# A hybrid HGRN2 and Mamba-2 step with experts on one core: squares gathered before their product, 64-row sample products, and states decayed in the order of use

## The chip, the cores and the metric

The kernel runs on one core of a Trainium2 chip. The metric is the device time of the whole program in microseconds; lower is better.

## The reference, cut to what matters

One layer is applied to 256 prompt tokens and to 32 sample tokens (8 sequences of 4) with the same weights. In the kernel they are one matrix of T = 288 rows.

```python
q, fr, iv, g, z, xbc, dt, gate_a, gate_b = split(x @ w_in)
# HGRN2: 8 heads of 128 x 128 state
o, s_hg_new = hgrn2_recurrence(silu(q), 1 - f, iv, log f, s_hg)
out_a = (rms_norm(o, per head) * sigmoid(g)) @ hg_proj
# Mamba-2: 32 heads of 64 channels, 4 groups, state 128
x, B, C = split(silu(causal_conv(xbc)))
dt = softplus(dt + dt_bias); acum = cumsum(dt * a)
w[t, s] = (C_t . B_s) * exp(acum_t - acum_s) * dt_s      # s <= t
y = w @ x + (C h0) * exp(acum) + d_skip * x
y = rms_norm(y * silu(z), per group of 512 channels) @ ssd_proj
x = layer_norm(ALPHA * x + (sigmoid(gate_a) * out_a + sigmoid(gate_b) * y) @ w_out)
# then the best 4 of 32 experts for each token (SwiGLU, 1024 wide), and a second layer norm
```

The outputs are both groups' rows and the new HGRN, SSM and convolution states.

## The kernel before, in words

Everything is written for the engines by hand: each has its own instruction stream, and semaphores order them. There is no planner; the order in the text is the order of execution on each engine. All weights are fp32 and come in through SyncE's queue.

A first block transposes x, projects and convolves the x, B and C columns, and takes the first forget-gate columns. The second block holds the rest, in these stages on TensorE:

- **dt products and scores** (lines 1778 to 1801): `project(0)`, then some twenty small products that give the running sums A of dt times a, in PSUM banks 4, 5 and 6, then C B for four groups, each as 256, 128 and 32 columns. `project(i)` (line 1746) is one of the 56 filler projections: 8 matmuls of 128 x 288 columns from a ring of two 2 MB weight chunks, into one PSUM bank, copied out by ScalarE's `evacuate(i)`. The filler before 34 all use bank 7, so each waits for the copy of the one before. `rows_of(c, t)` (line 1758) is a filler with tokens as output rows, often cut in two halves.
- **x to token rows** (lines 1804 to 1816): 15 steps of four transposes. VectorE weights the first twelve by dt, and from the fifth on each step waits for VectorE's operation four steps back.
- **sample states** (lines 1818 to 1849): for each of 8 sequences the SSM state is transposed, read with C, decayed on GpSimd (L928), updated and stored.
- **the pair loop** (lines 1855 to 1903), i from 0 to 18: iteration i spreads A of two heads over the partitions (L1861) and adds the causal mask (L1862); ScalarE takes the exponentials (L1088 to L1090), VectorE multiplies with the scores (L1380). Two iterations later TensorE forms y of that pair: the state's part from `yint` through a 32-row product (L1872), two prompt parts (L1875, L1877), the sample part (L1879). VectorE adds the skip term (L1387) and gates with z (L1390). One iteration later ScalarE squares (L1096), and TensorE sums the squares over partitions with a ones matrix, accumulating the four pairs of a group in bank 6 (L1886); VectorE reads each group (L1396). A filler ends each iteration.
- **HGRN chunks** (lines 1905 to 2011): k transposed (L1914), scores (L1923), final SSM states (L1939), sums of chunks, a chain of states on VectorE (L1447 to L1450), outputs, and for the samples a read of the loaded states `Sb` (L2009, L2011). GpSimd weights x for the final states at the start of this stage (L939).
- **HGRN sample states** (lines 2013 to 2051): GpSimd masks v (L943) and decays `Sb` in four pieces (L948); for each piece TensorE forms a state sum (L2021), and VectorE adds it (L1484). Then o is transposed by heads (L2046, L2048) and scaled on ScalarE into `onT` (L1163). Fillers stand between.
- **branches**: ssd_proj (L2062), hg_proj (L2075), w_out (L2088), router.
- **experts** (lines 2219 on): 32 blocks of 64 token slots. A block needs 6 pieces of 2 MB. SyncE loads them (L816) into 9 buffers and for each waits until the matmuls (L2243, L2248) have used the piece nine before.

The queue order on SyncE around the change is: store of the HGRN states (L799, waits for the four adds of L1484), ssd_proj pieces 0 and 1 (L807), then the reload of x and the vectors.

Of the kernel before, what the change touches and what calls it, by code (L numbers as in the profile page):

```python
# [21 lines left out]
P = 128  # L22
# [67 lines left out]
def build(nc, x_prompt, x_sample, state_hgrn, state_ssm, state_conv, hg_lower_bounds, w_in, hg_norm_w, hg_proj,  # L90
# [24 lines left out]
    with ctx:  # L115
# [354 lines left out]
        neg = at("neg", 102, [P, SC], BF16)  # L470
# [3 lines left out]
        yint = at("yint", 88, [P, GW])  # L474
        sq = [at(f"sq{i}", kb, [P, T]) for i, kb in enumerate((90, 151.25))]
# [89 lines left out]
        r_ss = S("pair_squares_summed")  # L565
# [31 lines left out]
        h_nc = S("o_transposed_copied")  # L597
        g_s, g_b = S("ssd_branch_ready"), S("ssd_branch_gated")
# [147 lines left out]
        with nc.Block() as block:  # L746
# [159 lines left out]
            def _(pool):  # L906
                g = nc.gpsimd
                pstep.on(pool)
                g.memset(cbm[:, :, 3 * P:SC], 0.0).then_inc(q_cz, 1)
# [10 lines left out]
                for cols in (slice(0, P), slice(2 * P, 3 * P)):  # L920
                    pstep(g.tensor_scalar(neg[:, cols], tri[:], -1.0, 1e30, ALU.add, ALU.mult))
                g.tensor_scalar(neg[0:32, 3 * P:SC], smask[:], -1.0, 1e30, ALU.add, ALU.mult).then_inc(q_neg, 1)
# [10 lines left out]
                for w in wbuf:  # L933
                    g.memset(w[:, 3 * P:SC], 0.0).then_inc(r_wz, 1)
# [10 lines left out]
                for half in range(2):  # L945
                    for c in range(2):
# [46 lines left out]
            def _(act):  # L993
# [30 lines left out]
                evacuate(0)  # L1024
                act.wait_ge(q_A, 1)
# [7 lines left out]
                for g in range(SG):  # L1033
                    act.wait_ge(q_cb, g + 1)
                    a.copy(cbm[:, g, 0:3 * P], ps[:, g, 0:3 * P])
                    a.copy(cbm[0:32, g, 3 * P:SC], ps[0:32, g, 3 * P:SC]).then_inc(q_cm, 1)
                for i in range(1, 4):
                    evacuate(i)
# [41 lines left out]
                for i in range(NPAIR + 3):  # L1080
                    if i < NPAIR:
# [3 lines left out]
                        for n in (2 * i, 2 * i + 1):  # L1085
                            act.wait_ge(r_ab, n + 1)
                            w, e = wbuf[n % WB], ps[:, n % 4, :]
                            a.activation(w[:, 0:2 * P], e[:, 0:2 * P], ACT.Exp, bias=nav[:, 0, n:n + 1])  # L1088
                            a.activation(w[:, 2 * P:3 * P], e[:, 2 * P:3 * P], ACT.Exp, bias=nav[:, 1, n:n + 1])
                            a.activation(w[0:32, 3 * P:SC], e[0:32, 3 * P:SC], ACT.Exp, bias=nav[0:32, 2, n:n + 1]).then_inc(r_e, 1)  # L1090
# [16 lines left out]
                act.wait_ge(r_rs, SG)  # L1107
# [1200 lines left out]
```

## Time and profile before

| | us |
|---|---|
| median of 3 runs | 1597.84 (1595.46 to 1598.42) |
| the profiled execution | 1600.48 |
| its span, first to last instruction | 1598.8 |
| TensorE busy | 1515.0 (95%) |
| VectorE, ScalarE, GpSimd busy | 457.7, 282.5, 108.7 |

The span is one execution's; the terms below are taken from it. A busy TensorE isn't TensorE at its peak: matmuls are pipelined and their ends are modelled, so durations of a stage are read from one start to the next. From about 680 us on the stage is that of the experts; all before is the layer's mixer and the router.

### The profile page before, as it was taken

The numbers are of one execution on the slowest core, as the hardware profiler recorded it, in microseconds if no ns is written. First come the engines' busy times: TensorE is split into PE (matmuls) and PEld (weight loads), VectorE is DVE, ScalarE is ACT, GpSimd is POOL, SyncE is SP. The second block draws the span as 40 slices with busy tenths as digits, with TensorE's granted clock in tenths as the row PEclk, the third lists the DMA queues.
The fourth block names the chain that finished last, engine by engine and source line by source line (L and its number), as shares of the span: only waits on it lengthen the run. The fifth ranks groups of instructions, "written<-read, shape, count | busy, mean of one in ns | idle before, by whom it ended". The sixth has DMA issues, their size and how long they took to land.

```text
span 1598.8 us, 21164 instructions
## 1 busy us (share of the span) xinstructions
PE 1515.0 (95%) x8360; PEld 775.5 (49%) x8361; DVE 457.7 (29%) x895; ACT 282.5 (18%) x649; POOL 108.7 (7%) x104
## 2 busy tenths in 40 slices
PE   9999999989999999899999999999999999899896
PEld 7777777645566776433333333333333333333332
DVE  3552454336442014612211211121122122121123
ACT  1222435333121000510111101010010010110102
POOL 1001221001040150200000000000000000000000
PEclk9998999999999999999999999999999999999999
DMA  6345485213526865599999999999999999999995
GB/s 201 114 150 166 156 249 176 104 55 106 185 79 189 263 255 214 220 427 427 428 427 429 428 428 428 429 428 428 429 428 428 429 428 428 429 428 428 429 428 238
DMA packets 102855, 501.19 MB, mean 313 GB/s; under 512 B 7223, under 2 KB 43615, under 8 KB 78079
## 3 DMA queue, kind: packets, MB, share of 16 engines
q1 hardware_dynamic: 100938, 499.37, 78.0%
q10 hardware_dynamic: 1864, 1.08, 0.2%
q8 instruction: 38, 0.62, 0.2%
q14 instruction: 15, 0.12, 0.0%
HBM read 484.76 MB, written 15.67 MB: 313 GB/s over the span
## 4 chain that ended last, share of the span: by engine, by line
PE 56%; DMA 26%; DVE 4%; ACT 3%; POOL 1%; issue 1%; DVEq 0%; SPq 0%; ACTq 0%
DMA wGU<-in_w_gu 25%; PE ps L2243 15%; PE ps L1755 10%; PE ps L2248 10%; PE ps L1768 4%; PE ps L2062 3%; PE ps L2075 2%; PE ps L2088 2%; PE ps L2201 1%; PE ps L2182 1%; POOL Sb L948 1%; DMA ringS<-in_ssd_proj 1%; DVE up L1656 1%; DVE up L1658 1%; DVE act_values L1659 1%; PE ps L1830 1%
## 5 line engine op out<-in xcount | busy, mean ns | idle before, releaser
L2243 PE MATMUL ps<-wGU,xe 128*64 128x512 f32 x2048 | 454.7, 594 | 33.9 <-DMA wGU<-in_w_gu 33.2
L2243 PEld LDWEIGHTS ps<-wGU,xe 128*64 128x64 f32 x2048 | 143.7, 137 | 326.2 <-issue 257.3
L2248 PE MATMUL ps<-wD,aT 128*64 128x512 f32 x1024 | 226.8, 595 | 6.3 <-ACT aT L1240 6.3
L1755 PE MATMUL ps<-xT,ring 128*128 128x288 f32 x704 | 182.6, 415 | 2.1 <-PEq L199 2.1
L1755 PEld LDWEIGHTS ps<-xT,ring 128*128 128x128 f32 x704 | 133.4, 193 | 43.4 <-issue 4.8
L2248 PEld LDWEIGHTS ps<-wD,aT 128*64 128x64 f32 x1024 | 70.6, 137 | 140.4 <-issue 128.0
L1656 DVE TENSOR_SCALAR up<-ps 128x512 f32<-128x512 f32 x32 | 22.1, 692 | 378.8 <-PE ps L2223 378.8
L1234 ACT ACTIVATE sg<-ps 128x512 f32<-128x512 f32 x32 | 19.1, 597 | 536.9 <-PE ps L2223 536.9
L1662 DVE COPY ysb<-ps 64x512 f32<-64x512 f32 x32 | 22.2, 694 | 282.3 <-PE ps L2252 282.3
L391 PE MATMUL ps<-xT,ring 128*128 128x288 f32 x320 | 78.1, 407 | 0.0
L391 PEld LDWEIGHTS ps<-xT,ring 128*128 128x128 f32 x320 | 60.6, 190 | 17.1 <-issue 0.5
L2062 PE MATMUL ps<-ynT,ringS 128*128 128x288 f32 x256 | 62.5, 406 | 0.3 <-DMA ringS<-in_ssd_proj 0.3
L2201 PE MATMUL ps<-ysb,gT 128*128 128x512 f32 x128 | 59.4, 606 | 0.0
L1768 PE MATMUL ps<-ring,xT 128*128 128x512 f32 x128 | 58.8, 606 | 0.0
L1245 ACT COPY ysb<-ps 64x512 f32<-64x512 f32 x32 | 18.5, 579 | 221.1 <-PE ps L2252 221.1
L2062 PEld LDWEIGHTS ps<-ynT,ringS 128*128 128x128 f32 x256 | 48.6, 190 | 14.1 <-DMA ringS<-in_ssd_proj 0.8
L2167 PE MATMUL ps<-hp,psel 128*64 128x512 bf16 x396 | 48.6, 379 | 0.2 <-DVE hp L1618 0.2
L1639 DVE TENSOR_TENSOR yacc<-yacc,ps 128x512 f32<-128x512 f32 x60 | 41.3, 688 | 25.2 <-PE ps L2201 25.2
L2201 PEld LDWEIGHTS ps<-ysb,gT 128*128 128x128 f32 x128 | 22.9, 189 | 35.1 <-issue 35.1
L1380 DVE TENSOR_TENSOR wbuf<-wbuf,cbm 128x416 f32<-128x416 f32 x32 | 19.0, 593 | 64.5 <-ACT wbuf L1090 64.5
L1768 PEld LDWEIGHTS ps<-ring,xT 128*128 128x128 f32 x128 | 24.4, 195 | 26.3 <-issue 25.1
L928 POOL TENSOR_TENSOR hst<-hst,dec 128x2048 f32<-128x2048 f32 x8 | 29.2, 3652 | 95.3 <-PE ps L1830 95.3
(480 smaller groups left out, 1418.0 us busy)
## 6 DMA issues: line engine op xcount, KB each, us to landing
wGU<-in_w_gu SPq DMA_DIRECT2D x128, 2048.0 KB, 37.2
wD<-in_w_down SPq DMA_DIRECT2D x64, 2048.0 KB, 37.1
ring<-in_w_in SPq DMA_DIRECT2D x21, 2048.0 KB, 8.9
out<-hst SPq DMA_DIRECT2D x8, 1024.0 KB, 5.8
ringS<-in_ssd_proj SPq DMA_DIRECT2D x4, 2048.0 KB, 12.5
out<-Sb SPq DMA_DIRECT2D x2, 2048.0 KB
ring<-in_hg_proj SPq DMA_DIRECT2D x2, 2048.0 KB, 8.4
ring<-in_w_out SPq DMA_DIRECT2D x2, 2048.0 KB, 9.0
```

Source lines behind the costliest of these rows:

```text
L391: last = m.matmul(ps[:, 4 + mt, 0:T], ring[n][:, k, mt * P:(mt + 1) * P], xT[:, k, :], start=(k == 0), stop=(k == KD - 1))
L1639: v.tensor_tensor(y, y, p, ALU.add).then_inc(m_sa, 1)
L1656: dstep(v.tensor_scalar(up[:], ps[:, B_U, :], LIMIT + 1.0, 1.0 - LIMIT, ALU.min, ALU.max))
L1755: last = m.matmul(ps[:, b, 0:T], ring[c % 2][:, k, n * P:(n + 1) * P], xT[:, k, :], start=(k == 0), stop=(k == KD - 1))
L1768: last = m.matmul(ps[:, b, :], xT[:, k, t0:t0 + rows], ring[c % 2][:, k, :], start=(k == 0), stop=(k == KD - 1))
L2062: last = m.matmul(ps[:, 7 - c % 2, 0:T], ringS[n % 2][:, k, (c % 2) * P:(c % 2) * P + P], ynT[:, k, :], start=(k == 0), stop=(k == XT_ - 1))
L2075: last = m.matmul(ps[:, 4 + c % 2, 0:T], ring[n][:, k, (c % 4) * P:(c % 4) * P + P], onT[:, k, :], start=(k == 0), stop=(k == HH - 1))
L2088: last = m.matmul(ps[:, b, :], mT[:, k, t0:t0 + rows], ring[n][:, k, :], start=(k == 0), stop=(k == KD - 1))
L2167: last = m.matmul(ps[half[h], B_X, :], psel[:, t, :], hp0[t][:, i, CW * h:CW * h + CW], start=False, stop=(t == 1 and i == 2))
L2201: return m.matmul(ps[:, bank, :], gT[:, t * P:(t + 1) * P], ysb[j % 2][:], start=True, stop=True)
L2243: last = m.matmul(ps[half[h], bank, :], xe[:, f, hx, :], wgu[n][:, k, col + CW * h:col + CW * h + CW], start=(i == 0 and k == 0), stop=False)
L2248: last = m.matmul(ps[half[h], B_Y, :], aT[:, k, i - 4, :], wdn[n][:, k, CW * h:CW * h + CW], start=(i == 4 and k == 0), stop=False)
```

## The change

The 416 columns that hold a head's weights are reordered (samples first, then the second prompt block, then the first), so that the sample part can be a product over 64 rows: 32 rows of x and 32 rows of the state's part, whose weights are a fixed identity. The mask product shrinks to 288 columns. The state's part is written into spare rows of `xdt` instead of `yint`. Squares of a group are added up on VectorE, and one ones product a group follows, the last one behind the HGRN scores. `project(1)` moves between the small dt products, `project(2)` behind the scores, `project(3)` behind the sixth transpose step. GpSimd decays the four `Sb` pieces in the order in which they are used, and VectorE waits for one of them at a time. The sample rows of o are transposed by two full transposes and scaled on VectorE.

```diff
-        neg = at("neg", 102, [P, SC], BF16)
+        neg = at("neg", 102, [P, T], BF16)
-        yint = at("yint", 88, [P, GW])
-        sq = [at(f"sq{i}", kb, [P, T]) for i, kb in enumerate((90, 151.25))]
+        sqa = [at(f"sqa{i}", 88 + 1.125 * i, [P, T]) for i in range(2)]
+        sq = [at(f"sq{i}", kb, [P, T]) for i, kb in enumerate((90.25, 151.25))]
...
+        def gathered(k):
+
+            return 3 * (k // 4) + k % 4
...
 # GpSimd
-                g.memset(cbm[:, :, 3 * P:SC], 0.0).then_inc(q_cz, 1)
+                pstep(g.memset(cbm[:, :, 0:32], 0.0))
+                g.tensor_copy(cbm[32:64, :, 0:32], ident[32:64, 32:64].unsqueeze(1).broadcast_to([32, SG, 32])).then_inc(q_cz, 1)
+                pool.wait_ge(q_cz, 1)
...
-                    g.memset(w[:, 3 * P:SC], 0.0).then_inc(r_wz, 1)
+                    g.memset(w[:, 0:32], 1.0).then_inc(r_wz, 1)
...
-                for half in range(2):
-                    for c in range(2):
+                for c in range(2):
+                    for half in range(2):
                         s = Sb[half][:, :, 4 * c:4 * c + 4, :]
...
 # ScalarE
                 evacuate(0)
+                evacuate(1)
                 act.wait_ge(q_A, 1)
...
-                for i in range(1, 4):
+                for i in range(2, 4):
                     evacuate(i)
...
                         act.wait_ge(r_z, k + 1)
-                        if k >= 2:
-                            act.wait_ge(r_ss, k - 1)
-                        a.activation(sq[k % 2][:], ynT[:, k, :], ACT.Square).then_inc(r_sq, 1)
+                        if k % 4 == 0 and k >= 8:
+
+                            act.wait_ge(r_ss, k // 4 - 1)
+                        if k % 4 and k > 4:
+
+                            act.wait_ge(r_sa, gathered(k - 4 if k % 4 == 2 else k - 2))
+                        elif k == 3:
+                            act.wait_ge(r_sa, gathered(1))
+                        a.activation(sqa[k // 4 % 2][:] if k % 4 == 0 else sq[k % 2][:], ynT[:, k, :], ACT.Square).then_inc(r_sq, 1)
...
-                act.wait_ge(r_rs, SG)
-                a.activation(rsb, rsb, ACT.Sqrt).then_inc(r_rt, 1)
                 for j in range(4):
                     act.wait_ge(h_kt, j + 1)
                     a.copy(kpt[:, j // 2, 512 * (j % 2):512 * (j % 2) + 512], ps[:, j, :]).then_inc(h_kc, 1)
+                act.wait_ge(r_rs, SG)
+                a.activation(rsb, rsb, ACT.Sqrt).then_inc(r_rt, 1)
...
-                    a.activation(onT[:, h, :], ps[:, h % 4, 0:T], ACT.Copy, scale=hgw[:, h:h + 1]).then_inc(h_nc, 1)
+                    a.activation(onT[:, h, 0:SEQ], ps[:, h % 4, 0:SEQ], ACT.Copy, scale=hgw[:, h:h + 1]).then_inc(h_nc, 1)
...
 # VectorE
-                v.tensor_tensor(yint[:]..., ps[:, 6, :]..., eA[:]..., ALU.mult).then_inc(r_yi, 1)
+                for q in range(SG):
+                    last = v.tensor_tensor(xdt[32:64, 2, GW * q:GW * q + GW]..., ps[bands[q], 6, :]..., eA[bands[q], :]..., ALU.mult)
+                last.then_inc(r_yi, 1)
...
-                for i in range(NPAIR + 3):
+                for i in range(NPAIR + 5):
...
-                    k = i - 3
+                    k = i - 4
+                    if 0 <= k < NPAIR and k % 4:
+
+                        a = sqa[k // 4 % 2]
+                        dve.wait_ge(r_sq, k + 1)
+                        if k > 1:
+                            dve.wait_ge(r_sa, gathered(k) - 1)
+                        v.tensor_tensor(a[:], a[:], sq[k % 2][:], ALU.add).then_inc(r_sa, 1)
+                    k = i - 5
                     if k >= 0 and k % 4 == 3:
 
-                        dve.wait_ge(r_ss, k + 1)
+                        dve.wait_ge(r_ss, k // 4 + 1)
...
-                    dve.wait_ge(h_sd, 4)
+                    dve.wait_ge(h_sd, j + 1)
...
+                dve.wait_ge(h_ot, 1)
+                for c in range(2):
+                    v.tensor_tensor(onT[:, 4 * c:4 * c + 4, SEQ:T], ps[:, 4, P * c:P * c + P]..., hgw[:, 4 * c:4 * c + 4]..., ALU.mult).then_inc(h_os, 1)
...
 # TensorE
+                project(1)
                 m.matmul(ps[0:32, 5, 0:P], d0, tri[:], start=True, stop=True)
...
-                project(1)
+                project(2)
                 for j in range(15):
...
-                    if j in (3, 7):
-                        project(2 + j // 4)
+                    if j == 5:
+                        project(3)
...
+                def squares_of(g):
+
+                    if g > 0:
+                        pe.wait_ge(r_rs, g)
+                    pe.wait_ge(r_sa, 3 * g + 3)
+                    m.matmul(ps[:, 6, 0:T], ones[:], sqa[g % 2][:], start=True, stop=True).then_inc(r_ss, 1)
...
-                            m.matmul(ps[:, n % 4, 0:SC], identb[:], neg[:], start=False, stop=True).then_inc(r_ab, 1)
+                            m.matmul(ps[:, n % 4, 0:T], identb[:], neg[:], start=False, stop=True).then_inc(r_ab, 1)
...
-                        m.matmul(y[:, 2 * P:T], yint[band, (k % 4) * P:(k % 4 + 1) * P], ident[band, band], start=True, stop=False,
-                                 tile_position=(32 * (k // 4), 0))
                         for p, w, x in half:
-                            m.matmul(y[p, 0:2 * P], xdt[:, 0, x], w[:, 0:2 * P], start=False, stop=False)
+                            m.matmul(y[p, 2 * P:T], xdt[0:64, 2, x], w[0:64, 0:32], start=True, stop=False)
                         for p, w, x in half:
-                            m.matmul(y[p, P:2 * P], xdt[:, 1, x], w[:, 2 * P:3 * P], start=False, stop=False)
+                            m.matmul(y[p, 0:2 * P], xdt[:, 0, x], w[:, T - P:SC], start=False, stop=False)
                         for p, w, x in half:
-                            last = m.matmul(y[p, 2 * P:T], xdt[0:32, 2, x], w[0:32, 3 * P:SC], start=False, stop=True)
+                            last = m.matmul(y[p, P:2 * P], xdt[:, 1, x], w[:, 32:T - P], start=False, stop=True)
...
-                    if i >= 3:
-                        k = i - 3
-                        if k % 4 == 0 and k > 0:
-                            pe.wait_ge(r_rs, k // 4)
-                        pe.wait_ge(r_sq, k + 1)
-                        m.matmul(ps[:, 6, 0:T], ones[:], sq[k % 2][:], start=(k % 4 == 0), stop=(k % 4 == 3)).then_inc(r_ss, 1)
+                    k = i - 5
+                    if k in (3, 7, 11):
+                        squares_of(k // 4)
...
                     last.then_inc(h_sc, 1)
+                squares_of(3)
                 rows_of(10, 0, first=False)
...
+                pe.wait_ge(r_rs, SG)
                 rows_of(10, 1, final=False)
...
                 project(I_GA + 7)
+                project(I_GB)
                 state_sum(1)
-                project(I_GB)
+                project(I_GB + 1)
                 state_sum(2)
-                project(I_GB + 1)
+                pe.wait_ge(h_n, 3)
+                for c in range(2):
+                    last = m.transpose(ps[:, 4, P * c:P * c + P], ots[:, c, :], ident[:])
+                last.then_inc(h_ot, 1)
+                project(I_GB + 2)
                 state_sum(3)
-                project(I_GB + 2)
                 project(I_GB + 3)
-                pe.wait_ge(h_n, 3)
                 pe.wait_ge(h_sa, 4)
...
                     for t in range(2):
-                        m.transpose(ps[:, h % 4, P * t:P * t + P], otok[:, t, h * P:(h + 1) * P], ident[:])
-                    band = bands[h % 4]
-                    m.matmul(ps[:, h % 4, SEQ:T], ots[band, h // 4, :], ident[band, band], start=True, stop=True,
-                             tile_position=(32 * (h % 4), 0)).then_inc(h_nt, 1)
+                        last = m.transpose(ps[:, h % 4, P * t:P * t + P], otok[:, t, h * P:(h + 1) * P], ident[:])
+                    last.then_inc(h_nt, 1)
...
                 pe.wait_ge(h_oc, 5)
+                pe.wait_ge(h_os, 2)
```

The tiles of A (`ax`), the score copies and the causal mask are filled in the new column order; they keep their sizes but for the mask. Where a row of the diff would run long, "..." inside it stands for an unchanged rearrangement.

## Rows read from the trace of the kernel before

**Rows 1.** Busy time by stretch, expert stage: stretch, length, engines' busy time, granted clock, DMA share, GB/s.

```profile
700.00:1000.00 300.00, 295.85 (x1487) 110.66 (x1483) 60.15 (x135) 35.11 (x66) 0.00 (x0) 1.00 1.01 428
```

**Rows 2.** Waits in total, SyncE and TensorE: us, times, longest.

```profile
SPq L816 <- PE ps L2243: 429.2, 123, 7.2
...
PE ps L1886 <- ACT sq L1096: 9.2, 14, 2.0
```

**Rows 3.** Chain of waits from 120 us on: start, us, what.

```profile
137.95 1.15 PE ps L1799 x2
...
145.25 6.17 PE ps L1755 x16
...
153.17 3.88 PE ps L1755 x16
```

**Rows 4.** Busy time by stretch, dt products and project(1); the third number from the right is the clock.

```profile
135.00:136.00 1.00, 1.00 (x10) 0.90 (x10) 0.61 (x5) 0.01 (x1) 0.00 (x0) 0.90 1.02 340
...
149.00:150.00 1.00, 1.00 (x4) 0.75 (x4) 0.00 (x0) 0.00 (x0) 0.00 (x0) 0.78 1.04 285
```

**Rows 5.** Timeline of TensorE, one iteration of the pair loop: start, us, instruction.

```profile
291.33 0.34 PE L1861 MATMUL ps<-ax,m 96*128 96x416 bf16 x1
...
292.13 0.40 PE L1872 MATMUL ps<-ident,yint 32*128 32x32 f32 x2
292.46 0.65 PE L1875 MATMUL ps<-wbuf,xdt 128*64 128x256 f32 x4
...
293.27 0.30 PE L1879 MATMUL ps<-wbuf,xdt 32*64 32x32 f32 x4
293.99 0.75 PE L1886 MATMUL ps<-sq,ones 128*128 128x288 f32 x2 [0.42 <-ACT sq L1096]
294.58 4.04 PE L1755 MATMUL ps<-xT,ring 128*128 128x288 f32 x16
```

**Rows 6.** Timeline of TensorE, the loop's first and following instructions.

```profile
261.41 0.34 PE L1861 MATMUL ps<-ax,m 96*128 96x416 bf16 x1
...
380.31 1.91 PE L1914 MATMUL ps<-ident,kT 128*128 128x128 f32 x16
...
387.18 3.70 PE L1768 MATMUL ps<-ring,xT 128*128 128x512 f32 x8
```

**Rows 7.** Chain of waits, half a row block and a 32-row block.

```profile
332.64 3.43 PE ps L1768 x8
...
346.14 1.88 PE ps L1771 x64
```

**Rows 8.** Instructions on tile ynT, 360 to 400 us: duration in ns, min/median/max.

```profile
L1390 DVE TENSOR_TENSOR ynT<-ynT,ysk x3: 457/458/3432, 364.8 to 375.8; 128x288 f32<-128x288 f32 x3
```

**Rows 9.** Timeline of GpSimd and VectorE; in brackets the idle time before, and its releaser.

```profile
375.26 7.42 POOL L939 TENSOR_TENSOR xdt<-xdt,dtmp 128x2048 f32<-128x2048 f32 x2 [115.96 <-PE ps L1879]
...
408.82 0.69 DVE L1447 TENSOR_TENSOR U<-ps,gate 128x512 f32<-128x512 f32 x1 [9.28 <-PE ps L1961]
...
459.79 3.75 POOL L943 TENSOR_TENSOR vm<-vts,bs 128x1024 f32<-128x1024 f32 x2 [77.12 <-PE ps L2011]
...
460.40 0.42 DVE L1470 TENSOR_TENSOR ots<-ps,gts 128x256 f32<-128x256 f32 x1 [7.34 <-ACT junk L1150]
...
472.72 3.85 DVE L1478 TENSOR_TENSOR ots<-ots,hss 128x256 f32<-128x256 f32 x1
480.18 2.29 DVE L1484 TENSOR_TENSOR Sb<-Sb,ps 128x2048 f32<-128x2048 f32 x1 [3.60 <-POOL Sb L948]
```

**Rows 10.** Timeline of TensorE, state sums and the first ssd_proj matmuls.

```profile
482.61 2.09 PE L2021 MATMUL ps<-vm,kps 32*128 32x512 f32 x8 [5.95 <-DVE Sb L1484]
...
495.19 1.14 PE L2021 MATMUL ps<-vm,kps 32*128 32x512 f32 x8
...
525.36 5.01 PE L2062 MATMUL ps<-ynT,ringS 128*128 128x288 f32 x20
```

**Rows 11.** Timeline of SyncE's queue: the store of the HGRN states.

```profile
498.71 6.17 SPq L799 DMA_DIRECT2D out<-Sb  x2
```

**Rows 12.** Busy time by stretch behind that store (last two columns DMA share and GB/s).

```profile
520.00:522.00 2.00, 2.00 (x10) 1.55 (x9) 0.00 (x0) 0.32 (x1) 0.00 (x0) 1.00 0.39 124
```

More of the change, by code:

```diff
@@ L564, in build @@
         r_sq = S("pair_squares_ready")
-        r_ss = S("pair_squares_summed")
+        r_sa = S("pair_squares_gathered")
+        r_ss = S("group_squares_summed")
         r_rs = S("group_squares_read")
@@ L597, in build @@
         h_nc = S("o_transposed_copied")
+        h_ot, h_os = S("sample_o_transposed"), S("sample_o_copied")
         g_s, g_b = S("ssd_branch_ready"), S("ssd_branch_gated")
@@ L919, in _ @@
                 pstep(g.memset(neg[:], 0.0))
-                for cols in (slice(0, P), slice(2 * P, 3 * P)):
+                for cols in (slice(32, T - P), slice(T - P, T)):
                     pstep(g.tensor_scalar(neg[:, cols], tri[:], -1.0, 1e30, ALU.add, ALU.mult))
-                g.tensor_scalar(neg[0:32, 3 * P:SC], smask[:], -1.0, 1e30, ALU.add, ALU.mult).then_inc(q_neg, 1)
+                g.tensor_scalar(neg[0:32, 0:32], smask[:], -1.0, 1e30, ALU.add, ALU.mult).then_inc(q_neg, 1)
                 pool.wait_ge(q_exp, 1)
@@ L1034, in _ @@
                     act.wait_ge(q_cb, g + 1)
-                    a.copy(cbm[:, g, 0:3 * P], ps[:, g, 0:3 * P])
-                    a.copy(cbm[0:32, g, 3 * P:SC], ps[0:32, g, 3 * P:SC]).then_inc(q_cm, 1)
-                for i in range(1, 4):
+                    a.copy(cbm[:, g, 32:SC], ps[:, g, 32:SC])
+                    a.copy(cbm[0:32, g, 0:32], ps[0:32, g, 0:32]).then_inc(q_cm, 1)
+                for i in range(2, 4):
                     evacuate(i)
@@ L1322, in _ @@
                     dstep(v.tensor_copy(part[:], ats[:]))
-                    v.tensor_copy(ax[bands[i], 0:2 * P], part[:, 0:2 * P])
-                    last = v.tensor_copy(ax[bands[i], 2 * P:SC], part[:, P:T])
+                    v.tensor_copy(ax[bands[i], 0:32], part[:, 2 * P:T])
+                    v.tensor_copy(ax[bands[i], 32:T - P], part[:, P:2 * P])
+                    last = v.tensor_copy(ax[bands[i], T - P:SC], part[:, 0:2 * P])
                     if i < 2:
@@ L1369, in _ @@
                 dve.wait_ge(r_in, NB)
-                v.tensor_tensor(yint[:].rearrange("p (h d) -> p h d", d=SP_), ps[:, 6, :].rearrange("p (h d) -> p h d", d=SP_),
-                                eA[:].unsqueeze(2).broadcast_to([P, HPG, SP_]), ALU.mult).then_inc(r_yi, 1)
+                for q in range(SG):
+                    last = v.tensor_tensor(xdt[32:64, 2, GW * q:GW * q + GW].rearrange("p (h d) -> p h d", d=SP_),
+                                           ps[bands[q], 6, :].rearrange("p (h d) -> p h d", d=SP_),
+                                           eA[bands[q], :].unsqueeze(2).broadcast_to([32, HPG, SP_]), ALU.mult)
+                last.then_inc(r_yi, 1)
                 dve.wait_ge(q_cm, SG)
@@ L1798, in _ @@
                     b_, c_ = convBC[:, g, :], convBC[:, SG + g, :]
-                    m.matmul(ps[:, g, 0:2 * P], b_[:, 0:P], c_[:, 0:2 * P], start=True, stop=True)
-                    m.matmul(ps[:, g, 2 * P:3 * P], b_[:, P:2 * P], c_[:, P:2 * P], start=True, stop=True)
-                    m.matmul(ps[0:32, g, 3 * P:SC], b_[:, 2 * P:T], c_[:, 2 * P:T], start=True, stop=True).then_inc(q_cb, 1)
-                project(1)
+                    m.matmul(ps[:, g, T - P:SC], b_[:, 0:P], c_[:, 0:2 * P], start=True, stop=True)
+                    m.matmul(ps[:, g, 32:T - P], b_[:, P:2 * P], c_[:, P:2 * P], start=True, stop=True)
+                    m.matmul(ps[0:32, g, 0:32], b_[:, 2 * P:T], c_[:, 2 * P:T], start=True, stop=True).then_inc(q_cb, 1)
+                project(2)
                 for j in range(15):
@@ L1854, in _ @@
                 pe.wait_ge(r_ud, NB)
-                for i in range(NPAIR + 3):
+                for i in range(NPAIR + 5):
                     if i < NPAIR:
```

10 lines of the change are left out of this document (6 added, 4 removed).

## The prediction, made before the changed kernel was seen

> **What bounds the kernel now.** I read the busy time by stretch first. In the expert stage the DMA moves 428 GB/s at a full busy share, without a gap [rows 1], and SyncE, which issues the expert pieces, spends 429 us waiting for the expert matmuls to free a buffer [rows 2]. Its first such wait is for piece 9, which needs the first matmuls of the first block. From there on the stage is a saturated stream whose length doesn't depend on the change; its start does. So a microsecond that TensorE reaches the first block earlier is a microsecond off the end. Ahead of that block TensorE works with hardly a gap, and the chain of waits runs along its instructions; so the sum is made on TensorE, from the dt products to the first ssd_proj matmul, and each wait of another engine is checked against it.
>
> **Part A, dt products and scores.** The granted clock falls from 2.4 to 1.2 GHz behind a run of small dt products, at about 135.8, and is back at about 149.4 [rows 4], well into the projection that started at 145.25. That projection takes 6.17 us where its full-speed twin takes 3.88 [rows 3], so 2.3 us are lost there. A projection is 8 x 288 columns; 3.88 us at 2.4 GHz is 4.04 cycles a column. The four score groups run 416 columns each: 4 x 416 x 4 cycles are 5.5 us at 1.2 GHz and 2.8 at 2.4, so 2.8 of their 7.3 us (137.95 to 145.25) go to the clock; the last small products lose about 0.5 (estimate, by the same halving). At full clock throughout the change would give 5.6. But what TensorE does up to 135.7 is unchanged, so I expect the same fall, now inside project(1), which then costs again about 6.2; the dense work should lift the clock before the scores. That leaves 5.6 - 2.3 = 3.3. Against it: with project(3) behind the sixth transpose step, nine steps run in a row while VectorE weights x; I charge 0.3. Part A: **3.0**, ends 0 (the clock stays low through the scores as now) and 5.3. evacuate(1) stands ahead of ScalarE's wait for A, which now comes later than project(1) anyway. GpSimd's identity copy and wait at its queue's head delay by well under 1 us masks that are used much later.
>
> **Part B, the pair loop.** One full iteration [rows 5]: 0.80 us spreading two heads' A, 0.33 the old y_inter product, 0.81 the prompt parts, 0.72 the sample part with a wait of 0.42 for ScalarE's square, 0.59 the ones product, 3.88 a projection: 7.13. After the change the mask product has 288 columns for 416, twice: 0.80 - 2 x 128 / 2.4 GHz = 0.69. Sample and y_inter parts become one pair of 64-row products; I take 0.30, what the sample part takes now without its wait. The ones product and its wait go. New: 0.69 + 0.30 + 0.81 + 3.88 = 5.68. With half a row block (3.43) it is 5.23, with the 32-row block (1.88) 3.8 [rows 7].
> The loop now lasts 380.31 - 261.41 = 118.9 us [rows 6]. New: iterations 0 and 1, without y part but with a short wait for the copy of q, 9.4; six with a projection, 34.1; seven with half a row block, 36.6; the twelfth 3.8; 16 and 17 without new heads 4.6 and 3.1; three group products of 0.59, 1.8. Sum 93.4, gain 25.5. In it are 9.2 us of waits on squares [rows 2]: 0.4 in the turn shown, up to 2.0 elsewhere.
> The last group's product costs 0.6 behind the scores, and perhaps a wait: GpSimd's two weightings of x run from 375.26, when the last y is done, for 7.42 us [rows 9], and VectorE's gating of that y beside them takes 3.43 us, for 0.46 elsewhere [rows 8]. Three gathering adds of that group have two SBUF inputs as well, so they can be held until GpSimd's second operation ends and finish some 9 us behind the last y. TensorE meets the product at the same time (1.9 + 387.18 - 380.31 = 8.8 [rows 6, 7]), so I charge 0.3. The other adds of 0.46 lie beside: VectorE is busy some 2.8 us of each 5.2. The y_inter weighting in four parts lies behind ScalarE's exponentials before the loop. The late product also starts the root, the reciprocal and the weighting of y about 9.8 - 5.1 = 4.7 us later against the last y, and TensorE is 1.7 earlier; VectorE now waits 9.28 us for the chunk sums behind them [rows 9], so 2.9 are left. Part B: 25.5 - 0.9 = **24.6**. Ends: the 64-row product costs as much as both old ones, 19.3; and no wait at all, 26.
>
> **Part C, sample states and heads.** Now GpSimd decays four pieces, VectorE waits for the last of them at 480.18 and adds in 2.29 [rows 9], and TensorE has stood 5.95 us when the second state sum starts at 482.61; the low clock makes it 2.09 for 1.14 [rows 10] and slows the projection behind by about 1.3. With a wait for one decay each, in the order of use, VectorE is limited by what stands before: the last normalisation, held beside GpSimd for 3.85 us, ends at 476.57 [rows 9]. The adds then end at 478.9, 483.9 and so on, each before TensorE asks, since a projection now stands between. From 476.66 (482.61 - 5.95) TensorE has eight projections (8 x 3.88, and 0.1 to 0.2 more where something stands between: 31.9), three sums of 1.07 (3.2), two full transposes (0.3) and the heads' sixteen (k's sixteen are 1.91 long at 380.31 [rows 6]; 2.1 here): 37.5. So it is at the ssd_proj stage at 514.2 instead of 525.36 [rows 10], 11.2 earlier.
> The queue behind it moves less. SyncE issues the store of the states at 498.71, when the last add is done [rows 11], and the ssd_proj piece behind it; the transfers are over at about 520.8 [rows 12], 22.1 us after the add. The last add now ends at 492.2 + 2.3 = 494.5, so the piece lands at 516.6 to 517. TensorE wants it at 514.2: **what is late next is this load**, 2.7 us. Part C: 11.2 - 2.7 = **8.5**. Ends: 5, with the clock falling in that wait and a slower transfer, and 11.2.
> The adds run beside GpSimd's last decay. They have one input in PSUM, and such an operation, 0.42 us for 256 columns at 460.40, ran while GpSimd masked v [rows 9]. The Trainium skill (SBUF — State Buffer, on engine ports) has an exclusive lock that only VectorE operations with two SBUF inputs or a two-port mode contend for; the trace agrees in both rows. If it held all VectorE work, the first add would wait for 480.18 and Part C would be 1.9 less.
>
> **The sum.** 3.0 + 24.6 + 8.5 = 36.1. The profiled execution took 1600.48 (span 1598.8) and would take 1564.4; the median of the runs shown is 1597.84, 2.6 lower, so the forecast for a median is **1561.7**. The stages behind 525 move as a whole: their loads are issued at TensorE's own steps.
>
> **Rivals.**
> 1. Another chain takes over the loop: a square waits for an add, an add for a square, and TensorE keeps waits of about 0.5 in each iteration. For it: silu and table loads on ScalarE in the ninth, and two new waits in each turn. Against it: ScalarE and VectorE are busy under 3 us of 5.2. Part B gives 16 to 19, time about 1569. Chance 0.12.
> 2. The late load is worse (stores and piece slower than 22 us, the clock falling in the wait), or the low clock is kept through the scores. Gain 29 to 31, time about 1568. Chance 0.12.
> 3. No change: the stream of expert weights starts at a time of its own. SyncE's 429 us of waits on expert matmuls speak against. 1597.8, chance 0.02.
> 4. Slower: without the dense ones products and with small 64-row products, the clock could sit at 1.2 GHz in the loop. It decides from about 65% of the loop on: 93.4 us would grow by up to 93.4 x (6.17 / 3.88 - 1) = 55, less the 36 gained: up to 1617. The expert stage and the iteration shown hold 2.4 on waits as long as these, so chance 0.01.
> That the edits don't do what they say is excluded but for the clock, which is in A.
>
> **Numbers.** My forecast 0.73, rivals as above. Range 1555.5 (A and B at their upper ends, no late load) to 1571 (rivals 1 and 2). A measurement of this kernel can tell 0.2% from no change, about 3.2 us: faster 0.97, within it 0.02, slower 0.01.
>
> **What would show it.** Right: iterations of the loop near 5.7 and 5.2 us; no wait of TensorE on a square; one ones product a group; the second state sum without its 5.95 us wait; a wait of 2 to 4 us on the ssd_proj piece; the granted clock low for a few microseconds within project(1) and full in the scores; the expert stage at 428 GB/s as before. Wrong: pair products of over 1.3 us, VectorE's adds as what the group product waits for in all groups, or an expert stage that starts earlier and ends at the old time.

## The result, and the profile after

The changed kernel takes 1577.17 us in the median (1575.55 to 1577.94, 4 runs) against 1596.66 (1595.46 to 1598.42, 4 runs): ratio 0.9876, 95% interval 0.9859 to 0.9893. It gains 19.5 us where 36 were forecast, and lies above the range, whose upper end was 1571. The profiled execution took 1575.55 us, its span is 1573.6.

I cut both traces at the same marks of TensorE, and add two later kernels: "before, second look" is the kernel before with one DMA issued earlier, which changed nothing (`before_early` below), and "repaired" is the changed kernel with two repairs (`early_pad`). All are lengths in us between first instructions, read in one profiled execution of each kernel. No edit of TensorE's order lies in the first stretch. It still differs by up to 4.2 us between the rows here, and by 4.7 between all the profiled executions (133.0 to 137.7), so its differences aren't counted to the change.

| stretch | before | before, second look | after | repaired |
|---|---|---|---|---|
| start to first dt product | 133.5 | 135.9 | 136.6 | 137.7 |
| dt product to pair loop | 127.9 | 121.6 | 122.2 | 122.1 |
| pair loop | 118.9 | 117.2 | 93.7 | 93.7 |
| loop's end to first state sum | 91.1 | 91.5 | 92.0 | 92.0 |
| state sum to first ssd_proj product | 53.9 | 54.1 | 46.2 | 41.8 |
| ssd_proj to first expert product | 147.9 | 147.8 | 150.3 | 148.1 |
| first expert product to end | 925.6 | 925.6 | 932.5 | 925.3 |

TensorE's timeline after: one iteration of the loop, the first group's product, the last group's product, the state sums and the first ssd_proj product.

```profile
285.50 0.34 PE L1900 MATMUL ps<-ax,m 96*128 96x416 bf16 x1
...
286.20 0.30 PE L1912 MATMUL ps<-wbuf,xdt 64*64 64x32 f32 x4
...
287.24 4.15 PE L1786 MATMUL ps<-xT,ring 128*128 128x288 f32 x16
291.22 0.34 PE L1900 MATMUL ps<-ax,m 96*128 96x416 bf16 x1
...
304.40 0.75 PE L1888 MATMUL ps<-sqa,ones 128*128 128x288 f32 x2
...
352.54 1.97 PE L1948 MATMUL ps<-ident,kT 128*128 128x128 f32 x16
...
359.82 0.72 PE L1888 MATMUL ps<-sqa,ones 128*128 128x288 f32 x2 [0.49 <-DVE sqa L1417]
...
444.54 1.14 PE L2057 MATMUL ps<-vm,kps 32*128 32x512 f32 x8
...
453.56 1.14 PE L2057 MATMUL ps<-vm,kps 32*128 32x512 f32 x8
...
474.72 11.81 PE L1786 MATMUL ps<-xT,ring 128*128 128x288 f32 x48
490.77 4.66 PE L2099 MATMUL ps<-ynT,ringS 128*128 128x288 f32 x9 [4.24 <-issue]
```

The loop is what was forecast: an iteration takes 5.72 us (291.22 - 285.50), where the old one took 7.13 [rows 5], with no wait on a square. The second state sum, at 453.56, has no wait, where it had one of 5.95 us [rows 10]. TensorE has done its 48 filler matmuls at 486.53 (474.72 + 11.81), 38.8 us earlier than it came there before [rows 10], and then stands for 4.24 us until the ssd_proj piece has landed. The windows show that the clock falls behind that wait:

```profile
486.00:489.00 3.00, 0.53 (x3) 0.07 (x1) 0.00 (x0) 0.41 (x1) 0.00 (x0) 1.00 1.09 366
489.00:496.00 7.00, 5.23 (x11) 3.81 (x12) 0.00 (x0) 0.00 (x0) 0.00 (x0) 0.51 1.08 349
```

The third number from the right is the granted clock: 1.00 while TensorE mostly waits, 0.51 (the 1.2 GHz level) over the next 7 us.

The expert stage, which the forecast took as fixed, is 7 us longer. TensorE's waits, the queues (packets, MB, share) and one piece of the chain of waits show what is new in it:

```profile
PE ps L2281 <- DMA wGU<-in_w_gu: 23.0, 19, 2.5
PE ps L2281 <- issue: 12.0, 6, 2.3
...
q8 instruction: 77, 1.26, 0.3%
...
830.29 2.19 issue
832.48 15.65 PE ps L2281 x64
```

In the kernel before, the same views have one such wait and half the packets, and the same 64 matmuls are 1.9 us shorter:

```profile
PE ps L2243 <- issue: 0.7, 1, 0.7
...
q8 instruction: 38, 0.62, 0.2%
...
862.43 13.74 PE ps L2243 x64
```

q8 is the queue that the profile calls "instruction", and a packet is 16 KB (1.26 MB / 77). The profile doesn't say whose instructions it carries; that they are TensorE's is read from their spacing, since in the expert stage TensorE executes some 125 matmuls with as many weight loads between two packets, about 250 records. Before, the packets stop at 844 us, in the first round of the loop over six blocks. After, they go on to the end of the loop: nine in a round of 1,620 such records, four of them within 15 us at its turn (826.6, 829.5, 835.1, 841.6), where TensorE also waits for 2.2 us and the clock falls to the lower level for 3.4 us. So the loop's instructions were loaded once before, and are loaded again in every round after.

### The profile page after: what moved, and what is told of

Read it like the earlier page. It is cut to its first block, busy times and chain, and to the rows that moved or that the text cites. A ratio compares the mean times of both kernels' runs of the same rounds, so it can differ in the third digit from the quotient of the medians.

```text
span 1573.6 us, 21055 instructions
## 1 busy us (share of the span) xinstructions
PE 1498.5 (95%) x8291; PEld 763.3 (49%) x8291; DVE 471.6 (30%) x915; ACT 281.0 (18%) x649; POOL 108.9 (7%) x105
## 3 DMA queue, kind: packets, MB, share of 16 engines
q8 instruction: 77, 1.26, 0.3%
## 4 chain that ended last, share of the span: by engine, by line
PE 65%; DMA 19%; DVE 5%; issue 2%; ACT 1%; DVEq 0%; SPq 0%; ACTq 0%
PE ps L2281 20%; DMA wGU<-in_w_gu 18%; PE ps L2286 11%; PE ps L1786 11%; PE ps L1799 3%; PE ps L2099 3%; PE ps L2239 2%; PE ps L2113 2%; PE ps L2126 2%; PE ps L2220 1%; DVE up L1687 1%; DVE up L1689 1%; DVE act_values L1690 1%; DMA ringS<-in_ssd_proj 1%; PE ps L1862 1%
## 5 line engine op out<-in xcount | busy, mean ns | idle before, releaser
L2281 PE MATMUL ps<-wGU,xe 128*64 128x512 f32 x2048 | 459.5, 601 | 35.0 <-DMA wGU<-in_w_gu 23.0
L1687 DVE TENSOR_SCALAR up<-ps 128x512 f32<-128x512 f32 x32 | 22.1, 692 | 384.4 <-PE ps L2261 384.4
L2205 PEld LDWEIGHTS ps<-hp,psel 128*64 128x64 bf16 x396 | 23.1, 109 | 19.7 <-DVE hp L1649 0.4
```

The costliest lines, as they stand in the source:

```text
L1687: dstep(v.tensor_scalar(up[:], ps[:, B_U, :], LIMIT + 1.0, 1.0 - LIMIT, ALU.min, ALU.max))
L2205: last = m.matmul(ps[half[h], B_X, :], psel[:, t, :], hp0[t][:, i, CW * h:CW * h + CW], start=False, stop=(t == 1 and i == 2))
L2281: last = m.matmul(ps[half[h], bank, :], xe[:, f, hx, :], wgu[n][:, k, col + CW * h:col + CW * h + CW], start=(i == 0 and k == 0), stop=False)
```

## The experiments

Two questions came first: what lengthened the expert stage, and what the late load costs. The next ones undo one part each on the repaired kernel, and the last test a surprise.

**1 and 2. Where the loop lies in the instruction packets.** Tiny products, whose results nobody reads, move the loop's instructions without changing them. They stand ahead of TensorE's wait for the last expert mask, which was 2.7 us long. Each is an fp32 product and makes two matmul records, each with a weight load. 35 of them make 70 matmul records, for the 69 that the change removed; 29 of them, 58 records, added to the kernel before bring it to where the changed kernel lies (58 + 69 = 127), if a packet holds 128 pairs of a matmul and a weight load.

```diff
+                for _ in range(35):                      # 29 in pad_before, 64 in pad_period
+                    m.matmul(ps[0:1, 6, 480:481], ident[:, 0:1], ident[:, 0:1], start=True, stop=True)
                 pe.wait_ge(t_mk, 3)
```

> The kernel after with 35 tiny f32 matmuls (70 records with their weight loads, one column each, result never read) put on TensorE ahead of its wait for the last expert mask, so that as many matmul records stand ahead of the expert loop as in the kernel before. Theory (the loop's instructions come to lie differently in the packets of the instruction queue, and are loaded again in every round): the packets of that queue fall from 77 back to about 38 with none after 850 us, the issue waits of L2281 (12.0 us, 6 times) go to under 1.5 us, and the stage from the first expert matmul to the end is 7 us shorter: some 1570 us against 1577. Rival (the stage is longer because TensorE arrives with other timing, or by the DMA rate alone): the stage keeps its 7 us, 1577 us, or 1578 to 1580 with the cost of the tiny matmuls (up to 2 us).

> The kernel before with 29 such tiny matmuls (58 records) at the same place: 58 and the 69 records that the change took out make about 128, which is what the trace shows between two packets of the instruction queue in the expert stage (117 to 139 matmul records each), so that the loop lies in the packets as in the kernel after. Theory: the packets rise from 38 to about 77, the issue waits of L2243 appear (12 us, in five rounds), the stage is 7 us longer and the time about 1604 us against 1597. Rival: 38 packets and no change (1597 to 1599).

Measured: pad_after 1568.25 us (1566.11 to 1569.86), ratio 0.9822 (0.9806 to 0.9839), 8.9 below the kernel after; pad_before 1605.3 (1601.14 to 1607.23), ratio 1.0048 (1.0032 to 1.0064), 8.0 above the kernel before. In both the stretches between the first dt product and the experts are within 0.3 us of those without the padding, but for one in pad_after, where the late load costs 1.2 us more (a wait of 5.4 us for 4.2); first expert product to end is 925.1 us in pad_after and 932.8 in pad_before. The waits and q8 of pad_after:

```profile
PE ps L2283 <- DMA wGU<-in_w_gu: 32.7, 29, 1.2
...
PE ps L2283 <- issue: 0.7, 1, 0.7
...
q8 instruction: 38, 0.62, 0.2%
```

and of pad_before, which computes what the kernel before does:

```profile
PE ps L2245 <- issue: 12.3, 6, 2.6
...
q8 instruction: 78, 1.28, 0.3%
```

So the fault can be taken from one kernel and given to the other. It is neither the time at which TensorE arrives nor anything in the change's parts, but the number of instructions ahead of the loop, or the place that this number gives the loop (experiment 10 tells these apart).

How 0.6 MB more cost 7 us in a stage of 400 MB shows in the last turn. First the kernel after, from 1541 us on, then pad_after at the same place in its stream (last two columns: DMA share, GB/s):

```profile
1539.00:1541.00 2.00, 2.00 (x12) 0.44 (x8) 0.00 (x0) 0.00 (x0) 0.00 (x0) 1.00 1.00 426
1541.00:1543.00 2.00, 0.76 (x6) 0.29 (x6) 0.00 (x0) 0.00 (x0) 0.00 (x0) 1.00 0.80 328
...
1545.00:1547.00 2.00, 2.00 (x18) 0.84 (x16) 0.45 (x1) 0.45 (x1) 0.00 (x0) 1.00 0.48 205
1547.00:1549.00 2.00, 1.82 (x15) 0.93 (x12) 1.62 (x3) 1.08 (x3) 0.00 (x0) 1.00 0.48 205
```

```profile
1537.00:1539.00 2.00, 2.00 (x12) 0.61 (x10) 0.00 (x0) 0.00 (x0) 0.00 (x0) 1.00 1.02 434
1539.00:1541.00 2.00, 2.00 (x20) 0.99 (x18) 0.93 (x2) 0.60 (x1) 0.00 (x0) 1.00 1.04 442
```

In the kernel after only half of the 16 DMA engines work in the last 6 to 8 us of the stream: the share is 0.48, and the trace has 8 or 9 packets under way at a time from 1543.5 to 1549, where pad_after has 16 or 17 up to its stream's end. So eight engines are behind the others, and the last pieces land when these are done. Over the stage the moved bytes fall 3.7 us behind those of pad_after, in small steps, and the last 4 MB add 3.5. The 39 extra packets take 1.07 us each; if eight engines carried them all, each engine would have 5.2 us of them (estimate), which leaves 2.0 of the 7.2 seen without a cause. That the packets hold up the stream is argued from this; shown is that both come and go together. TensorE's own 12 us of waits and its clock seem to cost little by themselves: its waits for pieces are 9.7 us shorter for them (32.7 against 23.0), and the last byte of the stream comes as much later as the stage is longer.

**3 and 4. The late load.** SyncE's order alone is changed:

```diff
+                ssd_weights(0)
                 sp.wait_ge(h_sa, 4)
                 for half in range(2):
                     sp.dma_start(hg_rows(o_hg_s, half), Sb[half][:]...).then_inc(s_out, 16)
-                ssd_weights(0)
                 ssd_weights(1)
```

> The kernel after with one edit in SyncE's order: the first load of the SSD output weights is issued ahead of the wait for the summed sample state and of its two stores. Theory (the wait of 4.24 us ahead of the first product with these weights, and the half clock of 6.83 us behind it, are the late load): both go, the first expert matmul starts 7.0 us earlier and the time falls by 7, to about 1570 us. Rival (the stretch behind is bounded by another load or by the gated branch, so that the stall is only moved): the start of the expert stage comes under 3 us earlier, 1574 us or more.

> Both edits. Theory: they add up, 7 and 7: about 1563 us against 1577, which is the predicted 1561.7 but for 1 to 2 us. Rival: only one of the two counts, 1570 us.

Measured: early_load 1569.66 us (1568.38 to 1570.22), ratio 0.9832 (0.9816 to 0.9847), 7.5 below the kernel after; early_pad 1562.56 (1559.01 to 1564.69), ratio 0.9783 (0.9765 to 0.9801), 14.6 below. SyncE's queue and TensorE in early_load:

```profile
468.64 0.37 SPq L809 DMA_DIRECT2D ringS<-in_ssd_proj  x1
...
485.72 4.53 PE L2098 MATMUL ps<-ynT,ringS 128*128 128x288 f32 x18
...
486.00:491.00 5.00, 5.00 (x22) 3.95 (x21) 0.00 (x0) 0.33 (x1) 0.00 (x0) 1.00 1.02 303
```

The piece is issued when its buffer is free, 17 us ahead of its use; the wait is gone and the clock stays at 1.00. The stretch to ssd_proj is 4.4 us shorter and the one behind it 2.2 (46.2 to 41.8, 150.3 to 148.1). The two faults add up (8.9 and 7.5 alone, 14.6 together), and the kernel with both repaired takes the forecast's time to within 0.9 us.

**5. The squares undone.** A product with ones and its wait for each pair again; two pieces of the edit:

```diff
-                    if k in (3, 7, 11):
-                        squares_of(k // 4)
...
+                    if i >= 3:
...
+                        pe.wait_ge(r_sq, k + 1)
+                        m.matmul(ps[:, 6, 0:T], ones[:], sq[k % 2][:], start=(k % 4 == 0), stop=(k % 4 == 3)).then_inc(r_ss, 1)
```

> The same base, in which the squares alone are undone: no gathering adds, a product with ones for each pair, and its wait for ScalarE's square; the order of the row blocks, the 64-row product and the late root stay. Padding 12 matmuls fewer, so that the expert loop lies as in the base. Theory (the prediction's split of part B: 16 products of 0.59 against 4, that is 7.1 us, and 9.2 us of waits on squares): the loop grows by 16.3 us, the time to about 1578.9, and the waits on sq come back with 9 us in all. Rival (the waits were owed to the longer iteration of before and to the y_inter product, and shrink without it): waits under 3 us, time 1570 to 1573.

Measured: 1584.31 us (1583.2 to 1584.56), ratio 0.992 (0.9905 to 0.9934); 21.7 above early_pad, more than either theory. Two rows of the waits and the timeline, one iteration:

```profile
PE ps L1901 <- ACT sq L1104: 14.3, 14, 2.1
...
287.47 0.34 PE L1878 MATMUL ps<-ax,m 96*128 96x416 bf16 x1
...
290.08 0.75 PE L1901 MATMUL ps<-sq,ones 128*128 128x288 f32 x2 [0.80 <-ACT sq L1104]
...
294.55 0.34 PE L1878 MATMUL ps<-ax,m 96*128 96x416 bf16 x1
```

The iteration is 7.08 us (294.55 - 287.47), where the kernel before has 7.13. The narrower mask and the 64-row product are in this kernel, yet they bring almost nothing: the wait on the square is 0.80 for 0.42 [rows 5], 14.3 us in all for 9.2 [rows 2]. ScalarE's timeline in the same iteration shows why:

```profile
287.67 0.40 ACT L1013 COPY qT<-ps 128x288 f32<-128x288 f32 x1 [4.72 <-PE ps L1771]
...
289.60 0.43 ACT L1104 ACTIVATE sq<-ynT 128x288 f32<-128x288 f32 x1
```

ScalarE waits for the end of TensorE's filler, copies it out, does the six exponentials of two heads without a gap, and then the square: 2.36 us in all (289.60 + 0.43 - 287.67), and the ones product follows at 290.08. The y product of the same iteration isn't on this way: the square takes the y of the iteration before, and ScalarE doesn't wait for it. TensorE's own work up to the ones product runs beside these 2.36 us, so a shorter mask or y product only lengthens its wait. Without the ones product the wait is gone and they count: the old iteration less its wait and its ones product would be 6.12 us (7.13 - 0.42 - 0.59, an estimate), and the new one is 5.72.

**6. The sample states and heads undone.** All of part C is put back: decays by halves, a wait for all four, one projection between the sums, 32-row head products.

> The same base, in which all of part C is undone: GpSimd decays by halves, VectorE waits for all four decays, the state sums follow one projection each as before, and the heads carry their samples through 32-row products. Padding 7 matmuls fewer. Theory (part C without its late load is worth the predicted 11.2 us at the ssd_proj stage, now that the weights come early): the second state sum waits 5.5 to 6 us, the clock falls there again, the time is 10 to 11 us longer, 1573 to 1574. Rival (the wait of before was that of VectorE's normalisation and comes from part B's timing): under 6 us, 1568 or less.

Measured: 1572.29 us (1570.04 to 1572.77), ratio 0.9846 (0.9832 to 0.9861), 9.7 above early_pad. In its timeline the wait and the half-speed sum are back:

```profile
453.36 2.09 PE L2052 MATMUL ps<-vm,kps 32*128 32x512 f32 x8 [5.95 <-DVE Sb L1510]
```

First state sum to ssd_proj is 53.3 us where the repaired kernel has 41.8, 11.4 longer; the stretch behind is 0.9 shorter. So the forecast's 11.2 for this part stands.

**7. Part A undone, alone and again.**

```diff
-                project(1)
                 m.matmul(ps[0:32, 5, 0:P], d0, tri[:], start=True, stop=True)
...
-                project(2)
+                project(1)
                 for j in range(15):
```

> The kernel with the early load and the padding (1562.6 us), part A alone undone: project(1) stands behind the scores again, project(2) and (3) behind the fourth and eighth transpose step, the copies of their results in the order of before. Theory (as the trace of after shows: with dense projections between the small dt products the clock doesn't fall): the granted clock falls to 1.2 GHz near 136 to 149 us again, project(1) takes 6.2 us for 4.1, the stretch from the first dt product to the first state transpose is 32.1 us instead of 26.5 and the time is 5.6 us longer: 1568.2. Rival (the prediction's: the fall comes from what stands ahead of the dt products and was absent from the after run by chance): 3 us or less, 1565.6 at most.

> The same with part A undone, again. Theory (part A is worth nothing when the clock falls in project(0)): within 1.5 us of early_pad_again on either side, as before, with 1561.2 against 1562.6. Rival (the prediction's part A of 3.0 us; the first comparison was chance): 1565 us or more.

> The early load and 34 tiny matmuls for 35: a second measurement of that version on the chip and in the rounds of the next kernel. 1562 to 1563 us by all theories, 38 packets.

Measured: undo_a 1561.24 us (1558.81 to 1562.27), and in the second set undo_a_again 1560.95 (1559.46 to 1563.01) beside early_pad_again 1561.01 (1559.31 to 1561.15); ratios 0.9775, 0.9783 and 0.9774. My theory for undo_a, 1568.2, is wrong: in this execution, with TensorE's old order, the clock doesn't fall behind the small products. Its timeline has the fall in project(0) (5.81 us where the kernels before and after show 4.12), over before the first dt product.

**8 and 9. Part A alone on the kernel before, and a second look at that kernel.**

> The kernel before with part A alone: project(1) between the small dt products, project(2) behind the scores, project(3) behind the sixth transpose step, the copies in the order of after. The number of TensorE's instructions is that of before. Theory (part A saves only where the granted clock would fall behind the dt products for 13.65 us, as in the profiled execution of before; elsewhere the fall of 3.4 us lies ahead, in project(0), and part A saves nothing): the median falls by 0 to 3 us, under the 5.65 that the two traces show; the profile shows either no long fall and dt to state transposes in 26.4 us, or the fall ahead of it. Rival (part A is worth its 5.65 in every run): 1591.6 to 1592.

> The kernel before with the early load alone (TensorE's order untouched). In the trace of before the load had landed before TensorE asked for it (its transfers were over at 520.8, the first product starts at 525.36), so both theories expect no change of more than 1.5 us: 1596 to 1599. What it tells apart is in its profile, a second look at TensorE's order of before: theory (the long fall of the clock is one of two courses that this order can take) leaves open either 32.1 us from the first dt product to the state transposes, with a fall near 136, or 26 us with a fall near 129; the rival (this order always has the long fall) expects the former.

Measured: a_alone 1595.95 us (11 runs) against 1595.76 (21 runs), ratio 1.0004 (0.9995 to 1.0013); before_early 1596.06, ratio 1.0001 (0.9992 to 1.001). Part A is worth nothing that can be measured. Windows of the kernel before, and below those of before_early, whose TensorE order is the same:

```profile
129.00:136.00 7.00, 6.58 (x36) 5.24 (x37) 2.86 (x19) 5.32 (x9) 4.29 (x17) 0.99 0.72 211
136.00:150.00 14.00, 14.00 (x47) 9.99 (x45) 0.87 (x7) 3.73 (x15) 0.00 (x0) 0.52 1.05 323
```

```profile
129.00:136.00 7.00, 5.79 (x19) 4.33 (x19) 2.20 (x16) 3.63 (x7) 4.28 (x17) 0.76 0.59 176
136.00:150.00 14.00, 14.00 (x91) 11.49 (x90) 3.60 (x16) 5.71 (x18) 0.00 (x0) 1.00 1.05 326
```

One order, two courses. Either the clock falls ahead of the dt products, for 3.4 us at a cost of 1.7 in project(0), or behind them, for 13.7 us, and then the scores run at half speed. The profiled execution of before took the second, and had another fall in the pair loop (3.4 us at 323.5; its loop is 118.9 us for 117.2 in the second look). The mean granted clock of each run, an indirect sign, says that this is rare: of 41 timed runs of the kernel before beside these experiments, three are below 0.99, at 1599.98 to 1600.32 us, like the profiled one with 1600.48; the others are at 0.990 or more and take 1592.66 to 1598.09. The profiled execution of pad_before took the long course too (127.9 us from dt product to pair loop), and at 0.983 it is the lowest of its six runs, of which the others have 0.987 to 0.991.

**10. The place in the packet, or the number of instructions?**

> The kernel with the early load and 64 tiny matmuls (128 records) in place of 35. Theory (a packet of the instruction queue holds 128 matmul records with their weight loads, and the place of the expert loop within a packet decides, not the number of instructions ahead of it): the loop lies as with no padding, the packets are 78 instead of 38 and the time is that of the early load alone, 1569.7 us, or up to 2 us more for the tiny matmuls. Rival (more instructions ahead of the loop, or the tiny matmuls themselves, cure it): 38 or 39 packets and 1562.6 to 1564 us.

Measured: 78 packets, first expert product to end 932.9 us, 1568.81 us (1565.77 to 1570.31), ratio 0.982. The base is early_load, with 1569.66 us and 77 packets. With 64 of the tiny products, 128 pairs, the fault is there as with none, while 35 of them had taken it away; so it is the place and not the number. The Trainium skill (Runtime: NRT & Kernel Launch, on instruction fetch) says that blocks of 16 KiB hold 256 instructions and that TensorE keeps 128 KiB of them; the packets of 16 KB here agree, and so does the return of the fault after 128 pairs. The same section of the Trainium skill calls the prefetch purely sequential and the cost of a block's edge mostly hidden. Here the trace decides: where the loop lies well, its rounds after the first run without a packet, and where it doesn't, the time of the packets isn't hidden, since the stage is bound by a saturated DMA.

## Why the prediction was wrong

In the order of its steps:

- **"A saturated stream whose length doesn't depend on the change; its start does"**, in the part on what bounds the kernel, is the step that failed most. The start moved as argued. The length grew by 6.9 to 7.6 us, since the change took 69 matmul records out ahead of a loop whose instructions had stayed loaded in the place where it lay before. Nothing in my sum counted instructions, and the queue page of before showed the 38 packets. No rival named it.
- **Part C's late load, 2.7 us**, named the right next wait, and mis-sized it. TensorE came 19.0 us after the last add (486.53 against 465.25 + 2.29), 0.7 earlier than I had (514.2 - 494.5), and the piece was usable 23.2 us after it instead of 22.1: a wait of 4.24. The clock's fall behind it, for 2 to 3 us more, I had put in the end of the range and not in the sum. Together 6.6 by the stretches, 7.5 by the medians.
- **Part A, 3.0 us**, is zero. The arithmetic of the clock was right for one execution. The step that failed is "I expect the same fall": the fall at 135.8 was one of two courses of the kernel before, and by the runs' clocks the rare one. The kernel after, in its profiled execution, has no fall there at all, which first looked like a gain of 5.65.
- **Part B, 24.6 us.** The new loop takes 93.7 us for 93.4 forecast. (The iteration with the 32-row block is 1.80 + 1.88 = 3.68 by its own rows, where the sum took 3.8.) The last group's product waits 0.49 for 0.3, and the stretch behind the loop, with that product in it, is 0.5 longer for 0.9 forecast. But the old loop is 117.2 us where the clock keeps up, so the gain is 23.0. The split was wrong: I priced 5.3 us for the y_inter product and 1.8 for the mask as if each were free to be taken. Without the squares' edit they give 1.7 at most: undo_squares has a loop of 117.2 us, like the second look, with one fall of the clock in it (3.4 us at 319.3), and such a fall cost the loop of before 1.7 (118.9 against 117.2).
- **Part C without the load, 11.2 us**, is 12.2 in the traces and 11.4 by undoing it.
- **The reference execution.** The sum took its gains from an execution 2.6 us above the median and subtracted the 2.6 as well. But two clock falls were in that execution, one priced in part A and one in the loop's 118.9, so a part of the 2.6 was subtracted twice.

The gains in usual executions are 0 + 23.0 + 12.2 = 35.2; from the first dt product on the table has 34.8 between the second look and the repaired kernel, and the medians have 34.7 (1597.27 against 1562.56). With 34.8, less 7.4 for the packets and 6.6 for the load, 20.8 are left; 19.5 were measured, with 2.7 either way by the interval. Rival 2 (a worse late load) was true, but its 1568 is the time without the packets. Rival 1 didn't come: in the loop TensorE waits on no square and no add. Rivals 3 and 4 are excluded by the start of the expert stage, 32 us earlier (641.06 against 673.21), and by the loop's 93.7 us.

The repaired kernel, at 1561 to 1562.6 us, beats both; with or without part A it is the same. That it meets the forecast of 1561.7 is errors that cancel: 36.1, less part A's 3.0, less 1.6 in part B, plus 1.0 in part C, plus the 2.7 of a load that is no longer late, is the 35.2 above.

What stays open: why eight of the DMA engines fall behind, and by 2.0 us more than the packets' own time (no view names a packet's engine), how long a loop may be and which places within a packet are good for it (only two places were tried, that of the kernel before and that of the kernel after), and what decides in an execution between the two courses of the clock.

## What to carry to other kernels

Count instructions as a term of the sum: where a loop on TensorE is long, look at the instruction queue's packets in the profile before and after, and if they go on through the loop, a few dozen instructions more or fewer ahead of it can give or take as much as an edit (8.9 and 8.0 us here). When a wait is about to be shortened, move the next load's issue in the same edit, as here past two stores in SyncE's queue. Before a wait is priced, look whether another engine's work beside it is what sets its end, as ScalarE's 2.36 us here. And before a clock fall in one profiled execution becomes a gain, compare that run's mean clock with those of the other runs.

## What the runs showed of the hardware

- A loop of TensorE's instructions, 1,620 matmul and weight-load records a round, ran with 38 instruction packets in the whole kernel or with 77 to 78, by its place in the instruction stream alone: 7.2 to 7.6 us of a stage of 925.
- While those packets went on, eight of the 16 DMA engines fell behind by some 7 us over the stage, and the stream ended at 205 GB/s for its last 6 to 8 us.
- The granted clock fell to the 1.2 GHz level behind a wait of TensorE of 4.24 us with dense work before and after it, and stayed there for 6.8 us.
- ScalarE's copy, six exponentials and square take 2.36 us of the iteration shown, and TensorE's wait on the square ends with them. So what an edit is worth depends on which others are in: undoing the squares' edit cost 21.7 us of part B's 23.0, and the other two edits bring 1.7 at most without it. Worked out from the rows, they bring 0.4 us an iteration once the wait is gone; no run has the squares' edit without them.
